# Edges of a long fused kernel: first loads, order of splits and gates, and stores by half

### What is the reference?

```python
def first_block(x, ...):
    x = x + 0.5 * _swiglu(_rmsnorm(x, n1_g), ffn1_w_in, ffn1_w_out)     # 1024 -> 2*2816 -> 1024
    h = _rmsnorm(x, n2_g)
    ... = jnp.split(h @ w_in, split_points, axis=-1)
    o_a = _mixer_a(...)                      # banded attention with a relative bias
    o_b = _mixer_b(...)                      # top-k attention with an index score
    merged = sigmoid(ga) * (o_a @ w_branch_a) + sigmoid(gb) * (o_b @ w_branch_b)
    x = x + merged @ w_out
    x = x + 0.5 * _swiglu(_rmsnorm(x, n3_g), ffn2_w_in, ffn2_w_out)
    return _rmsnorm(x, nf_g)

def second_block(x, ...):
    h = x
    for i in range(4):                       # stick-breaking, short conv, GLA, stick-breaking
        m = mixer_i(rms_norm(h, norm_gains[i, 0]))
        h = h + rms_norm(m, norm_gains[i, 1])
        f = squared_relu_mlp(rms_norm(h, norm_gains[i, 2]), ffn_w_up[i], ffn_w_down[i])
        h = h + rms_norm(f, norm_gains[i, 3])
    return h
```

### What was edited?

The identity moves out of `const` into a tensor `first`, together with the gain columns, and this one tensor is the only load that ScalarE issues. x is loaded by SyncE ahead of parts 0 and 2, the other tables ahead of part 4, and part 0 comes in two halves. In the first bound ScalarE and VectorE make the two halves of x's transpose (`turned_hi`, `turned_lo`) of tile 0 ahead of the splits of parts 0 and 1. In the bound with the final norm the split of part 2 comes ahead of tile 0's `turned_hi` and `turned_lo` and no longer behind them. In a gated feed-forward the last gate of iterations 0 and 1 (`activate(1, 1)`, `gate(1, 1)`) comes ahead of the splits of two parts, and those of iteration 2, tile 0, ahead of two more. In the last stage the closing products of tile 1 go bank by bank, so that bank 2 is done before bank 3 is begun on, and the store goes out in halves of 512 columns.

```diff
         proj = sb("proj", [P, NT, PCOLS])
         gain = sb("gain", [P, D])
-        gcol = sb("gcol", [P, TOTAL["column"] * KT])
+        first = sb("first", [P, P + TOTAL["column"] * KT])
         const = sb("const", [P, KCOLS])
...
         ps = ctx.enter_context(nc.psum_tensor("ps", [P, 8, BANK], F32))
-        ident = const[:, K_ID:K_ID + P]
+        ident, gcol = first[:, 0:P], first[:, P:P + TOTAL["column"] * KT]
         Y = arena[:, 0:2048].rearrange("p (t d) -> p t d", t=NT)
...
                 if n >= LOS:
                     wait_freed(sp, n - LOS)
+                if n == 0:
+                    sp.dma_start(raw[0][:, 0:PART // 2], w_parts[0, :, 0:PART // 2]).then_inc(half_in, 16)
+                    sp.dma_start(raw[0][:, PART // 2:PART], w_parts[0, :, PART // 2:PART]).then_inc(raw_in[0], 16)
+                    return
                 sp.dma_start(raw[n % LOS][:], w_parts[n:n + 1, :, :].rearrange("a p n -> (a p) n")
...
                 sp.dma_start(gain[:], gains[q:q + 1, :].to_broadcast([P, D])).then_inc(gain_in, 16)
+
+            def load_x(t):
+                sp.dma_start(x[:, t, :], x_in[t * P:(t + 1) * P, :]).then_inc(x_tile_in[t], 16)
+
+            def load_tables():
+                sp.dma_start(const[:], const_in).then_inc(const_sem, 16)
+                sp.dma_start(SUFFIX_STAGE, suffix_in).then_inc(suffix_in_sem, 16)
+                for dst, src in ((cw[:], conv_w), (wlow[:], gla_low), (wup[:], gla_up), (bgate[:], gla_b)):
+                    sp.dma_start(dst, src).then_inc(small_sem, 16)
...
                         if n in before:
                             load_gain(before[n])
+                        if n in (0, 2):
+                            load_x(n // 2)
+                        if n == 4:
+                            load_tables()
                         load_part(n)
                 elif kind == "store":
+                    sp.wait_ge(x_half, s["n_x"] - s["last_updates"] * (NT - 1))
                     for t in range(NT):
-                        sp.wait_ge(x_half, s["n_x"] - s["last_updates"] * (NT - 1 - t))
-                        sp.dma_start(out[t * P:(t + 1) * P, :], x[:, t, :]).then_inc(out_done, 16)
-                    sp.wait_ge(out_done, 16 * NT)
+                        for half in range(2):
+                            cols = slice(half * BANK, (half + 1) * BANK)
+                            if t == NT - 1:
+                                sp.wait_ge(x_half, s["n_x"] - 1 + half)
+                            sp.dma_start(out[t * P:(t + 1) * P, cols], x[:, t, cols]).then_inc(out_done, 16)
+                    sp.wait_ge(out_done, 32 * NT)
...
                 name=nc.get_next_instruction_name(), act_func_set_id=EXP_LN_SET, engine=mybir.EngineType.Activation))
-            act.dma_start(gcol[:], gain_cols).then_inc(column_in, 16)
-            act.dma_start(x[:, 0, :], x_in[0:P, :]).then_inc(x_tile_in[0], 16)
-            act.dma_start(const[:], const_in).then_inc(const_sem, 16)
-            act.dma_start(x[:, 1, :], x_in[P:2 * P, :]).then_inc(x_tile_in[1], 16)
-            act.dma_start(SUFFIX_STAGE, suffix_in).then_inc(suffix_in_sem, 16)
-            for dst, src in ((cw[:], conv_w), (wlow[:], gla_low), (wup[:], gla_up), (bgate[:], gla_b)):
-                act.dma_start(dst, src).then_inc(small_sem, 16)
+            act.dma_start(first[:], first_in).then_inc(first_in_sem, 16)
             def split_hi(n):
-                act.wait_ge(raw_in[n % LOS], 16 * (n // LOS + 1))
+                if n > 0:
+                    act.wait_ge(raw_in[n % LOS], 16 * (n // LOS + 1))
                 if n >= HIS:
                     wait_freed(act, n - HIS)
                 if COLUMNS[n] is None:
                     nc.scalar.activation(whi[n % HIS][:], raw[n % LOS][:], ACT.Copy).then_inc(hi_ready, 1)
                 else:
                     for kk in range(PANELS):
+                        if n == 0 and kk % 2 == 0:
+                            act.wait_ge(raw_in[0] if kk else half_in, 16)
                         cols = slice(kk * BANK, (kk + 1) * BANK)
                         nc.scalar.activation(whi[n % HIS][:, cols], raw[n % LOS][:, cols], ACT.Copy,
                                              scale=gcol[:, COLUMNS[n] + kk:COLUMNS[n] + kk + 1]).then_inc(hi_ready, 1)
-            act.wait_ge(column_in, 16)
+            act.wait_ge(first_in_sem, 16)
...
                 hi_to(first + 6)
                 activate(0, 1)
-                hi_to(first + 8)
+                hi_to(first + (6 if gated else 8))
                 activate(1, 1)
                 for i in range(2, iters):
                     after = place["down", i - 2][-1] + 1
-                    hi_to(after + (2 if gated else 1))
+                    hi_to(after + (0 if gated and i == 2 else 2 if gated else 1))
                     activate(i, 0, lambda t: hidden_hi(0 if i == 2 else i - 1, t))
...
                         root(stat, FINAL_NORM + t, FINAL_NORM + t + 1, s["n_var"] + t)
                     if s["turn"]:
-                        hi_to(part + (2 if t == 0 else 4))
+                        if t == 1 or s["add"] is not None:
+                            hi_to(part + (4 if t == 1 else 3 if s["final"] else 2))
                         for half in range(2):
                             turned_hi(s, t, half)
+                        if s["add"] is None:
+                            hi_to(part + 2 + 2 * t)
                         ins = squares(t, ROW_NORM + t)
...
                                                        ).then_inc(lo_ready, 1)
-            dve.wait_ge(column_in, 16)
+            dve.wait_ge(first_in_sem, 16)
...
                         halves(normed)
                     if s["turn"]:
-                        lo_to(part + (2 if t == 0 else 4))
+                        if t == 1 or s["add"] is not None:
+                            lo_to(part + (4 if t == 1 else 3 if s["final"] else 2))
                         turned_lo(s, t)
...
                     nc.vector.tensor_scalar(stat[:, NEG_RS, c], stat[:, RS, c], -1.0, None, ALU.mult).then_inc(norm_ready, 1)
                 if s["add"] is None:
+                    dve.wait_ge(const_sem, 16)
                     dve.wait_ge(small_sem, 64)
...
                 lo_to(first + 6)
                 gate(0, 1)
-                lo_to(first + 8)
+                lo_to(first + (6 if gated else 8))
                 gate(1, 1)
                 for i in range(2, iters):
                     after = place["down", i - 2][-1] + 1
-                    lo_to(after + (2 if gated else 1))
+                    lo_to(after + (0 if gated and i == 2 else 2 if gated else 1))
                     for t in range(NT):
...
         @block.tensor
         def _(pe):
-            pe.wait_ge(const_sem, 16)
+            pe.wait_ge(first_in_sem, 16)
...
                     ins.then_inc(ht_ready, 1)
-                def down_rows(i, j, kk, t, first):
-
+                def down_block(i, j, kk, t, c, first):
                     k = hidden_slots(s, i).start + 2 * j + kk
                     last = i == iters - 1 and j == downs - 1 and kk == 1
+                    ins = split_mm(ps[:, 2 * t + c, :], hhi[:, t, k, :], hlo[:, t, k, :], place["down", i][j],
+                                   2 * kk + c, first, last)
+                    if last:
+                        ins.then_inc(acc_ready, 1)
+                    return ins
+
+                def down_rows(i, j, kk, t, first):
                     for c in range(2):
-                        ins = split_mm(ps[:, 2 * t + c, :], hhi[:, t, k, :], hlo[:, t, k, :], place["down", i][j],
-                                       2 * kk + c, first, last)
-                        if last:
-                            ins.then_inc(acc_ready, 1)
+                        ins = down_block(i, j, kk, t, c, first)
                     return ins
...
                         for j, n in enumerate(place["down", i]):
                             weights(n)
+                            if nxt is None and t == NT - 1 and (i, j) == (iters - 1, downs - 1):
+                                for c in range(2):
+                                    for kk in range(2):
+                                        down_block(i, j, kk, t, c, False)
+                                continue
                             for kk in range(2):
```

More of the change, by code:

```diff
@@ L44 @@
 SPAN = 384
-K_ID, K_LE, K_COS, K_SIN, K_MASK, KCOLS = 0, 128, 192, 224, 256, 640
+K_LE, K_COS, K_SIN, K_MASK, KCOLS = 0, 64, 96, 128, 512
 ARENA = 6656
@@ L235, in constants @@
     f = np.arange(P)[None, :]
-    c[:, K_ID:K_ID + P] = p == f
     for block in (0, 2):
@@ L260, in sb_columns, with build @@
     return np.concatenate([v[:, 0:512], q[:, 0:512], k[:, 0:512], q[:, 512:], k[:, 512:], v[:, 512:]], 1)
-def build(nc, x_in, w_parts, gains, gain_cols, const_in, suffix_in, bias_line, conv_w, gla_low, gla_up, gla_b, out):
```

(9 more changed lines are left out.)

### Where does the old version spend its time?

How to read it: one execution, slowest core, us unless ns; L and a number is a source line. 1 busy time by engine, 2 the same in 40 slices (tenths; PEclk the granted TensorE clock), 3 DMA queues, 4 the chain that set the end, 5 groups by cost and what they waited for, 6 DMA issues and landing times.

```text
span 1849.4 us, 21983 instructions
## 1 busy us (share of the span) xinstructions
PE 1803.9 (98%) x8603; PEld 1478.2 (80%) x8603; DVE 1118.4 (60%) x1623; ACT 1049.9 (57%) x1648; POOL 141.9 (8%) x130
## 2 busy tenths in 40 slices
PE   6999999989999999999999999999999999999998
PEld 5788888768788787888887888887788888778887
DVE  5666564746666668754476654477366547677443
ACT  6565565545656576754475654376265537666442
POOL 0000010410000001101001100001011100001000
PEclk9999999999999999999999999999899999999999
DMA  7455455024355352555463545454055455335551
GB/s 297 150 191 200 153 205 204 13 91 177 144 203 186 136 214 92 192 182 188 155 236 140 194 182 182 182 194 182 12 193 182 182 182 194 137 135 194 184 183 68
DMA packets 44472, 310.32 MB, mean 168 GB/s; under 512 B 5313, under 2 KB 5569, under 8 KB 7761
## 3 DMA queue, kind: packets, MB, share of 16 engines
q1 hardware_dynamic: 42912, 306.20, 44.7%
q10 hardware_dynamic: 1184, 1.67, 0.2%
q0 software_dynamic: 272, 1.05, 0.2%
HBM read 307.85 MB, written 1.05 MB: 167 GB/s over the span
## 4 chain that ended last, share of the span: by engine, by line
PE 90%; DVE 5%; ACT 3%; DMA 1%; issue 1%; ACTq 0%; DVEq 0%
PE ps L1670 27%; PE ps L1672 26%; PE ps L1671 26%; PE ps L1741 2%; PE ps L1911 1%; PE ps L1664 1%; DVE wlo L1026 1%; DVE wlo L1021 1%; ACT whi L606 1%; DMA raw<-in_w_parts 1%; PE ps L2039 1%; DMA const<-in_const_in 1%; PE ps L2209 1%; PE ps L1955 1%; ACT whi L610 1%
## 5 line engine op out<-in xcount | busy, mean ns | idle before, releaser
L1670 PE MATMUL ps<-whi,xhi 128*128 128x512 f32 x1600 | 639.2, 400 | 9.3 <-DVE wlo L1021 4.1
L1672 PE MATMUL ps<-whi,xlo 128*128 128x512 f32 x1600 | 626.7, 392 | 0.0
L1671 PE MATMUL ps<-wlo,xhi 128*128 128x512 f32 x1600 | 625.9, 391 | 0.0
L1026 DVE SCALAR_TENSOR_TENSOR wlo<-raw,gcol,whi 128x512 fp32r<-128x512 f32 x704 | 492.5, 763 | 181.4 <-ACT whi L610 181.3
L610 ACT ACTIVATE whi<-raw,gcol 128x512 fp32r<-128x512 f32 x704 | 449.5, 713 | 170.4 <-PE ps L1672 140.5
L1021 DVE TENSOR_TENSOR wlo<-raw,whi 128x2048 fp32r<-128x2048 f32 x110 | 253.0, 2304 | 205.6 <-ACT whi L606 205.1
L1670 PEld LDWEIGHTS ps<-whi,xhi 128*128 128x128 f32 x1600 | 302.6, 189 | 73.2 <-DVE wlo L1021 4.5
L1672 PEld LDWEIGHTS ps<-whi,xlo 128*128 128x128 f32 x1600 | 301.9, 189 | 64.4
L1671 PEld LDWEIGHTS ps<-wlo,xhi 128*128 128x128 f32 x1600 | 302.8, 189 | 58.5
L606 ACT ACTIVATE whi<-raw 128x2048 fp32r<-128x2048 f32 x110 | 210.1, 1915 | 142.8 <-PE ps L1672 100.1
L1670 PE MATMUL ps<-whi,hhi 128*128 128x512 f32 x688 | 270.4, 393 | 0.1
(11 more groups left out here) (213 smaller groups left out, 1175.3 us busy)
## 6 DMA issues: line engine op xcount, KB each, us to landing
raw<-in_w_parts SPq DMA_DIRECT2D x286, 1024.0 KB, 4.8
gain<-in_gains SPq DMA_DIRECT2D x10, 512.0 KB, 6.4
x<-in_x ACTq DMA_DIRECT2D x2, 512.0 KB, 12.2
arena<-in_bias_line POOLq DMA_DIRECT2D x1, 1024.0 KB, 9.3
out<-x SPq DMA_DIRECT2D x2, 512.0 KB, 2.6
const<-in_const_in ACTq DMA_DIRECT2D x1, 320.0 KB, 12.0
proj<-in_suffix_in ACTq DMA_DIRECT2D x1, 128.0 KB, 17.3
wlow<-in_gla_low ACTq DMA_DIRECT2D x1, 64.0 KB, 20.0
```

Source lines behind the costliest of these rows:

```text
L1026: nc.vector.scalar_tensor_tensor(out=lo[:, cols], in0=whole[:, cols], scalar=gcol[:, COLUMNS[n] + kk:COLUMNS[n] + kk + 1], in1=hi[:, cols] ...
L1670: nc.tensor.matmul(out_ap, a_hi, wh, start=first, stop=False)
L1671: nc.tensor.matmul(out_ap, a_hi, wl, start=False, stop=False)
L1672: return nc.tensor.matmul(out_ap, a_lo, wh, start=False, stop=last)
```

### How long did it take before?

| what | before |
|---|---|
| median of 3 runs | 1851.92 us (1850.79 to 1852.13) |
| the profiled execution, its own time | 1851.23 us |
| its span | 1849.4 us |
| TensorE busy | 1803.9 us (98%) |
| VectorE, ScalarE busy | 1118.4 us (60%), 1049.9 us (57%) |
| chain that ended last: PE, DVE, ACT, DMA | 90%, 5%, 3%, 1% |
| waits of PE for DVE `arena` L1158 (the gate), before L1741 (the turn) | 7.0 us, 2 times, longest 3.5 us |
| granted clock 52.00 to 54.00, 54.00 to 56.00, 56.00 to 58.00 us | 0.50, 0.72, 1.00 |
| granted clock 468 to 470, 470 to 472, 472 to 474 us | 0.53, 0.61, 1.00 |

### What was predicted before the run?

TensorE, busy 98% of the span, was taken as the bound, so only its waits and slow running could be won: start 6.3, gates 11.5 and end 1.3 sum to 19.1 us, 1851.9 becoming 1832.8 us, range 1827 to 1840.

### Faster or slower?

New time over old: 0.9886, so faster.

The changed kernel takes 1831.34 us (median of 4 runs, 1829.84 to 1832.3), against 1852.03 us before (median of 4): a ratio of 0.9886 with a 95% interval of 0.9872 to 0.9900, or 20.7 us less.

What follows compares the result with a forecast made beforehand.

Steps and rivals of the forecast that it cites:

- The start: Kernel start: earlier identity and x, x turned before the first panel's split, bring the first product near 10.4 us; gain 6.3 us.
- The gates: Two gated stages: two splits moved behind the gate remove both TensorE waits and both slow stretches; gain 11.5 us.
- The end: Kernel end: ScalarE's second square starts at once, 0.7 us, and the first half is stored during the update, 0.6 us; gain 1.3 us.
- The stall for the squares of x: Kernel start: the squares of x, 1.2 us between parts 1 and 2, cost about 0.5 us.
- ScalarE's second square: Kernel end: bank 2's square is made during the last products, so the second starts at once, not at 1842.93 us; 0.7 us.
- The stores by half: Kernel end: the last x update takes 1.41 us for two halves, and the first is stored meanwhile; 0.6 us.
- all work behind these places simply moves ahead: Rest of the kernel, behind start, gates and end: all TensorE-bound, it simply moves ahead; no gain or loss of its own.
- The rival named in the prediction: Start: one queue delays parts 2 and 3, TensorE idles over 3 us, gates' wait moves; about 1857 us; slower has chance 0.02.

### Why was the prediction right, and where it was not?

The forecast was 1832.8 us in a range of 1827 to 1840; the kernel took 1831.34 us, 20.7 us less than before where 19.1 were expected. The main cause is that ScalarE and VectorE make the last gate of iterations 0 and 1 ahead of two splits and no longer behind them, so that TensorE no longer waits 3.5 us for it in each of the two gated stages and no longer runs at half clock behind the wait: 11.6 us by the two traces. With the order of splits and gates put back alone, both waits and both slow stretches came back, 10.6 us in the two stages and 8.7 us in the time. The second cause is that x is turned ahead of the splits of the first parts: 6.8 us at the start by the traces; with that order put back alone the kernel took 5.9 us more. That the sum came so near is in part luck: against its terms the start brought 0.5 us and the gates 0.1 more and the end 0.7 less, 2.7 us came from a place that had no term, and 1.9 us were lost on the way; these nearly cancel.

**The start (6.3 us expected, 6.8 measured).** The steps were that transposes begin when the identity has landed, near 6.5 us, and the first product near 10.4. They came at 5.01 and 9.16 us, so the product gained 8.05 us and not 6.8. The stall for the squares of x was taken as 0.5 us and was 0.64; a wait of ScalarE of 0.54 us for part 1 was not foreseen. What the prediction didn't separate is the part of the order: with the new loads and the old order of x and the splits the first turn of tile 1 came at 25.63 us, no earlier than in the kernel before (25.64). ScalarE and VectorE still stood at the splits until 13.3 and 14.3 us, so the first product came only 2.2 us earlier than before, and TensorE, behind 6.2 us of idle, lost 2.4 us by running its first four panels at half speed. Before, the identity landed only at 13.67 us, so the new order needs the new loads as well; that the new order with the old loads gains nothing is argued and wasn't tried, nor was which of the changed loads is needed.

**The gates (11.5 us expected, 11.6 measured).** The prediction priced each stage as 3.4 us of idle and 2.9 or 1.7 us of products at a granted clock of 0.50, 1.2 GHz, and held that moving two splits behind the gate removes both. So it was: 6.29 and 5.30 us, but with less room than was thought. The gate was to end near 44 us for a turn at 45.7; it ended at 38.38 for a turn at 38.80, 0.4 us ahead and not 1.7. The two parts were also separated, in the stages and not in the time of the whole. With the wait kept, and TensorE filled by 30 transposes, the granted clock stayed at 1.00, 2.4 GHz, and the stage still lost 3.7 us; without them it lost 1.6 to 1.7 us more. The time of the kernel shows only 0.3 us of the 3.3 us that the transposes brought back in the two stages. The length of the slow stretch isn't fixed: behind the same 3.5 us of idle the first stage lost 2.8 us to it in the kernel before and 1.7 us with the order put back (busy time times 1 minus granted clock), and behind 1.85 us of idle the clock fell in one stage and not in the other. The Trainium skill's page "TensorE: Matmul & The Clock Gate", section "What's actually happening", has the clock at one of just these two values, "binary", and names idleness as what halves it. On the two values the rows here agree: windows of 1 us read 0.50 or 1.00, but for those in which the clock changes, and values such as 0.53 or 0.61 are of stretches that hold both. On idleness they agree in these two stages (1.00 with 0.2 us of idle left, 0.5 behind 3.5 us) and less simply elsewhere, as the last part shows.

**The end (1.3 us expected, 0.6 measured).** This is the step that failed: that ScalarE's second square would start 0.7 us earlier because the first one is made during the last products. It starts when the last product ends, 0.04 us behind it, in the kernel before and in the changed one, and with the old order of banks alone put back too; the stretch from the last product to the end is 5.9 us with either order. In the kernel before, both things that the second square needs end together: the first square with its sum at 1842.93 and the last product at 1842.89. The prediction took the first for the only one; with it out of the way the other stood at the same place. The stores by half were worth their 0.6 us (3.02 to 2.44 us behind the last update).

**What the sum left out.** Two things of about the same size. The move of one split ahead of the turn of x in the bound of the final norm stood in the diff and not in the sum. By the traces it takes away a wait of 1.5 and one of 0.7 us, 2.7 us in all: the split used to stand between tile 0's halves and the update of tile 1. With the split put back alone the waits and the 2.7 us were back in the trace, but the median of 1832.61 us lies 0.7 to 1.3 us over the changed kernel's two medians, too little to tell with runs that spread over 5 us, so its worth for the whole stays open. And "all work behind these places simply moves ahead" was not quite so: 1.9 us were lost in stages that nothing had changed, 1.4 us of them behind the final norm, where the low clock of the GLA mixer took 9.9 us in place of 8.5. It took 8.5 us in three of nine traces and 9.9 to 10.2 in the other six, so this loss may be chance or may come with the change; no run decides it.

The rival named in the prediction, loads on one queue that starve TensorE at the start, didn't come: the longest stall behind the first product was 0.64 us, and no wait for a gate was left at a later turn.

### What carries over to other kernels?

A wait of a saturated engine costs more than its length where the clock falls behind it: read the granted clock of the windows behind each long wait, add half of the slow stretch, and look first at the order of work on the engine that releases the wait. Filling the wait with transposes that nothing reads kept the clock but hardly changed the time; moving the gate ahead of two splits removed wait and slow stretch. When an early load brings data sooner, check that the engines which must handle it first aren't occupied by other work until then, or nothing is won. To see what an operation waits for, compare its start with the ends of all its inputs: where two end within 0.04 us of each other, as at the end here, moving one of them wins nothing.

### What did the runs show of the hardware?

In nine traces of nearly the same kernel the low clock in stages that were the same in all took between 10.1 and 19.9 us (300 to 430, 960 to 1030 and 1240 to 1330 us together): 11.6 before, 13.2 and 13.5 in two traces of the changed kernel, 19.9 in the one with the old order of banks, which had a fall at 322 us that no other had. So a gain of 3 us that a trace shows can be missing from the median, as it was twice here.

What TensorE did before a fall was not always the same. In all nine traces it waits 4.1 us near 400 us, about 2.9 us near 1000 us and about 3.1 us in the GLA mixer. The clock fell at the first and the third in all nine, and at the second in eight: with the order of splits and gates put back it stayed at 1.00 behind 2.90 us of idle (to 998.17 us). The fall at 322 us came as TensorE ended a wait of 0.67 us, behind which the clock stayed at 1.00 in the changed kernel.

In the GLA mixer the granted clock stays at 0.50 for long while TensorE's records fill the windows (5.00 of 5.00 us busy): behind the wait of 3.1 us it works at the low clock for 17.1 us in the kernel before and for 19.7 us in the changed one. Half of the difference is the 1.3 us by which the two differ there. By windows of 1 us the clock fell 1.8 us behind the end of the wait in the kernel before, and 0.7 us ahead of it in the changed one.

The granted clock did not tell everything at the start. With x turned behind the splits, the first panels behind 6.2 us of idle took 1.28 us for three products, 0.427 us each, while the window there reads 1.00:

```profile
16.00:20.00 4.00, 4.00 (x11) 3.13 (x10) 3.93 (x6) 4.00 (x8) 1.09 (x1) 1.00 1.07 368
```

In the kernel before, at a granted clock of 0.50, products start just as far apart (50.37, 50.79, 51.22 us), so 0.427 us for 512 columns is the level of 1.2 GHz; from 20.16 us on a product takes 0.23 us, the other level. The Trainium skill's page "TensorE: Matmul & The Clock Gate", section "Wait — 56ns, not 53.3ns?", has 426.7 ns from start to start for 512 columns at 1.2 GHz, which the trace meets; its caution in "Seeing it yourself", that the clock's trace events have been "observed to be unreliable" on trn2, fits this place: where the clock matters, the spacing of the products should be read too.
